# A hybrid diffusion layer on one core: the transfer that zeroes the result rows is asked for three slices of w_in later

## The chip, the core and the metric

The kernel runs on one core of a Trainium2 chip. The metric is the device time of one execution in microseconds (us), and the figure compared is the median of several executions. In what follows TensorE (PE in rows) multiplies matrices and has its own weight loads (PEld), VectorE is DVE, ScalarE is ACT, GpSimd is POOL, and SyncE is SP, which does nothing here but ask for transfers (SPq is its queue, POOLq that of GpSimd).

## What is computed

One layer over two request groups that share the weights: 128 context tokens and 512 latent tokens, 640 rows of 1024 in all. In the reference:

```python
xn = rmsnorm(x, norm_mix_g) * (1 + sc1) + sh1
m, s_f, s_b = mixer(xn, w_in, conv_w, w_out, a_fwd, a_bwd, s_f0, s_b0, is_grid)
x = x + g1 * m
xn = rmsnorm(x, norm_ffn_g) * (1 + sc2) + sh2
x = x + g2 * hier_moe(xn, w_rg, b_rg, w_re, b_re, w1, w3, w2)
```

The six vectors of sh, sc and g come from silu(c) @ w_ada + b_ada (12 slices of 512 columns). The mixer projects with w_in (1024 x 3584, 7 slices of 512 columns), runs a gated convolution over three of its parts and a two-way retention over four, and projects with w_out. The mixture chooses one of 4 groups and 2 of its 8 experts for each row; 32 experts of 3 MB each are read in full. The final norms of both groups are outputs too.

## The kernel before

Each engine has one program, written in order by hand, and they meet at semaphores.

**Weights.** A ring of four large slots in SBUF takes, one after another, the *items* of a list: item 0 to 3 are four slices of w_ada, items 4 to 10 the seven slices of w_in, items 11 to 18 the other eight slices of w_ada, 19 and 20 the halves of w_out; after them the slots hold experts. Each item is 2 MB. SyncE asks for them in a loop over the items (lines 589 to 608), all on one queue. `released` makes it wait ahead of each until what stood in the slot has been used. So the order of transfers is the order in which they stand in that loop.

**Result rows.** The experts' results go to a tensor `half_rows` in HBM (`expert_out_rows` in rows; 2560 rows of 512 float32, 5.24 MB) by indirect transfers, much later. Rows that no expert writes must be zero, so one transfer (lines 600 to 604) writes zeros over all of it, from one zeroed strip `zeros` of SBUF that VectorE clears at the start. ScalarE waits for its end (`rows_zeroed`, line 1049) before its first copy into `modrow`, which lies where the strip lies; GpSimd waits for it ahead of the first results (line 855). After item ADA_FIRST + 3 = 7 SyncE asks for the gate and up weights of one expert that has a place of its own, `extra` (lines 605 to 608).

**The projection with w_in.** The slices are used in quarters, called *pieces*. For precision each weight piece is split into a high and a low part: ScalarE makes `w_hi` (lines 932 and 940), GpSimd makes `w_lo` = w - w_hi (lines 748 and 753), and TensorE multiplies three combinations (lines 1227, 1228, 1229). Both buffers are double. TensorE waits for `w_lo` of a piece before it begins with it (lines 1267 and 1288), and ScalarE may overwrite a `w_hi` once TensorE has finished the piece two before (`used_up`), so in a steady state it starts one piece each time that TensorE ends one.

**GpSimd's small transfers.** Between its pieces GpSimd asks for small tables on its own queue: at piece 4 the rope table and three rows of convolution taps (lines 757 to 760), at piece 5 the router's two weight matrices and two bias rows (lines 762 to 767), at piece 6 two states (lines 770 and 772). It does nothing else while it asks.

The pieces of the first three slices are 0 to 11 (the first three of them as six half-pieces), those of the slice n are 4n to 4n + 3. Item 9 is slice 5, whose first piece is 20.

Of the kernel before, what the change touches and what calls it, by code (L numbers as in the profile page):

```python
# [32 lines left out]
ADA_FIRST = 4  # L33
# [105 lines left out]
def layer(nc, a, y_prompt, y_sample, new_f, new_b):  # L139
# [8 lines left out]
    with ExitStack() as ctx:  # L148
# [250 lines left out]
        def slot_of(item):  # L399
            return SLOTS[item]  # L400
# [9 lines left out]
        def wide(item):  # L410
            if SLOTS[item] is None:
                return ada_second
            return ring[:, slot_of(item), 0:KT * SL].rearrange("p (k n) -> p k n", k=KT)
# [63 lines left out]
        def w_gate(s):  # L477

            if s == EXTRA:
                return extra[:, 0:KT * DE].rearrange("p (k n) -> p k n", k=KT)  # L480
            lo = 3 * D if s == RING else 0
            return expert_slot(s)[:, lo:lo + KT * DE].rearrange("p (k n) -> p k n", k=KT)
# [44 lines left out]
        def released(eng, slot, item):  # L527

            before = [n for n in range(item) if SLOTS[n] == slot]
            if not before:  # L530
                return
            kind, s = items[before[-1]]
            if item == FIRST_EXPERT_ITEM:
                eng.wait_ge(wout_mm, 2 * NT - 1 + (slot in (2, 3)))
            elif slot == 3 and len(before) == 1:

                eng.wait_ge(proj_mm, proj_groups(N_IN))
            elif kind == "ada":
                eng.wait_ge(mod_mm, s + 1)
            elif kind == "in":  # L540

                eng.wait_ge(w_lo_ready, 4 * (s + 1) + 3)
            else:
                eng.wait_ge(wout_mm, 2 * NT - 1 + s)
# [5 lines left out]
        def _(sp):  # L550
# [38 lines left out]
            for n, (kind, s) in enumerate(items):  # L589
                if n <= ADA_FIRST:  # L590
                    continue
                released(sp, slot_of(n), n)
                if kind == "ada":
                    src = ada_v[:, :, SL * s:SL * s + SL]
                elif kind == "in":
                    src = win_v[:, :, SL * IN_ORDER[s]:SL * IN_ORDER[s] + SL]
                else:
                    src = wout_v[:, :, SL * s:SL * s + SL]
                sp.dma_start(wide(n), src).then_inc(ring_in[slot_of(n)], 16)
                if n == ADA_FIRST + 2:  # L600
                    sp.wait_ge(cs_zero, 2)
                    sp.dma_start(half_rows.rearrange("(p r) n -> p r n", p=P),
                                 zeros.rearrange("p (a n) -> p a n", a=1).broadcast_to([P, 2 * 2 * TOK // P, SL])
                                 ).then_inc(rows_zeroed, 16)
                if n == ADA_FIRST + 3:
                    sp.dma_start(w_gate(EXTRA), gv[ONCE]).then_inc(ring_in[EXTRA], 16)
                    sp.dma_start(extra[:, KT * DE:].rearrange("p (k n) -> p k n", n=DE), uv[ONCE][:, 0:EXTRA_UP, :]
                                 ).then_inc(ring_in[EXTRA], 16)
# [1782 lines left out]
```

## Time and profile before

| | |
|---|---|
| median of 3 executions | 659.01 us (657.94 to 659.53) |
| the profiled execution | 655.93 us |
| its span, first to last instruction | 654.1 us |
| TensorE busy | 596.0 us (91%) |
| VectorE, ScalarE, GpSimd busy | 324.0, 154.0, 154.6 us |
| moved by DMA | 188.42 MB, mean 288 GB/s |
| mean granted TensorE clock | 0.981 |

The profiled execution was 1.83 us longer than its span, which is what lies around the first and the last instruction. Times in rows are counted from the first instruction. "Landing" of a transfer is the time from its issue until its semaphore tells that all of it is there. A row of a timeline gives start, duration, engine, line and operation, and in brackets how long the engine had stood idle and what it waited for.

### The profile page before, as it was taken

To read this page: it belongs to the slowest core of one execution; us is meant where nothing else is said; L and a number is where in the kernel's file an instruction comes from. 1 tells how busy PE (TensorE), PEld (TensorE's weight loads), DVE (VectorE), ACT (ScalarE), POOL (GpSimd) and SP (SyncE) were. 2 spreads that over 40 slices of the span, in tenths; PEclk is the share of its full clock that TensorE was granted. 3 is DMA by queue.
4 is the path that set the end of the run, shared out by engine and by line. 5 is a ranking of instruction groups with operands and counts; after the bars stand their busy time and mean duration, and the time that the engine had idled before them with its cause. 6 is when DMAs were issued, how large, how long until landed. Compare 5 with 4: busy or idle time off the path is not lost.

```text
span 654.1 us, 9020 instructions
## 1 busy us (share of the span) xinstructions
PE 596.0 (91%) x3679; PEld 424.6 (65%) x3679; DVE 324.0 (50%) x650; ACT 154.0 (24%) x298; POOL 154.6 (24%) x125
## 2 busy tenths in 40 slices
PE   3699999999999999999999799999999887978875
PEld 3579999988888876744688696555555444444421
DVE  1443117826070235746976864455456755334347
ACT  5235522113222223336221111101101000100123
POOL 0041652343342300012720011222212211111200
PEclk9989999999999999999999879999999999899999
DMA  7989950303213049987962989999999999999984
GB/s 268 386 318 369 361 166 1 129 0 129 85 45 129 0 158 375 379 303 252 369 194 97 362 319 381 416 420 416 420 417 416 421 418 416 421 419 417 406 339 186
DMA packets 53453, 188.42 MB, mean 288 GB/s; under 512 B 6001, under 2 KB 6185, under 8 KB 42273
## 3 DMA queue, kind: packets, MB, share of 16 engines
q1 hardware_dynamic: 45176, 166.33, 65.6%
q0 software_dynamic: 7264, 18.86, 7.8%
q10 hardware_dynamic: 968, 2.63, 1.1%
q8 instruction: 30, 0.49, 0.3%
q14 instruction: 15, 0.11, 0.0%
HBM read 172.28 MB, written 21.79 MB: 297 GB/s over the span
## 4 chain that ended last, share of the span: by engine, by line
PE 65%; DMA 18%; DVE 6%; SPq 5%; issue 2%; ACT 2%; POOL 1%; DVEq 0%; POOLq 0%; ACTq 0%
DMA ring<-in_w_up_e 12%; PE bank L1227 11%; PE bank L1228 11%; PE bank L1229 11%; PE bank L1581 8%; PE bank L1601 4%; PE bank L1186 3%; SPq L564 2%; PE bank L1443 2%; PE bank L1526 2%; DMA x<-in_x_sample 2%; PE bank L1573 1%; SPq L570 1%; DMA arena_cd<-expert_in_rows,idx 1%; PE bank L1463 1%
## 5 line engine op out<-in xcount | busy, mean ns | idle before, releaser
L1581 PE MATMUL bank<-ring,arena_ab 128*64 128x256 f32 x336 | 79.8, 392 | 11.6 <-DMA ring<-in_w_up_e 11.1
L753 POOL TENSOR_TENSOR w_lo<-ring,w_hi 128x1024 fp32r<-128x1024 f32 x25 | 61.3, 2453 | 107.7 <-ACT w_hi L940 107.6
L1585 PE MATMUL bank<-ring,arena_ab 128*64 128x256 f32 x336 | 79.8, 392 | 0.0
L1581 PEld LDWEIGHTS bank<-ring,arena_ab 128*64 128x64 f32 x336 | 46.6, 141 | 46.1 <-DMA ring<-in_w_up_e 17.5
L1751 DVE TENSOR_TENSOR arena_ab<-arena_ab,bank 64x256 f32<-64x256 f32 x32 | 19.4, 607 | 105.3 <-ACT arena_ab L1123 105.3
L1227 PE MATMUL bank<-arena_ab_r,w_hi 128*128 128x320 f32 x192 | 62.0, 323 | 4.1 <-DVE xn_lo L1751 2.9
L1227 PE MATMUL bank<-w_hi,arena_ab_r 128*128 128x512 f32 x160 | 63.3, 396 | 0.0
L861 POOL DMA_INDIRECT expert_out_rows<-arena_ab,row_out x31 | 31.5, 1017 | 133.3 <-DVE arena_ab L1751 127.5
L1228 PE MATMUL bank<-w_lo,arena_ab_r 128*128 128x512 f32 x160 | 62.9, 393 | 0.0
L1229 PE MATMUL bank<-w_hi,xn_lo 128*128 128x512 f32 x160 | 62.8, 392 | 0.0
L1228 PE MATMUL bank<-xn_lo,w_hi 128*128 128x320 f32 x192 | 59.8, 311 | 0.0
L1229 PE MATMUL bank<-arena_ab_r,w_lo 128*128 128x320 f32 x192 | 59.5, 310 | 0.0
L1123 ACT ACTIVATE arena_ab<-bank 64x256 f32<-64x256 f32 x32 | 12.0, 376 | 192.7 <-PE bank L1585 192.7
L940 ACT ACTIVATE w_hi<-ring 128x1024 fp32r<-128x1024 f32 x25 | 26.5, 1061 | 115.4 <-PE bank L1229 115.4
L1585 PEld LDWEIGHTS bank<-ring,arena_ab 128*64 128x64 f32 x336 | 46.6, 141 | 0.0
L1227 PEld LDWEIGHTS bank<-arena_ab_r,w_hi 128*128 128x128 f32 x192 | 36.7, 191 | 7.4 <-issue 5.0
L1601 PE MATMUL bank<-ring,arena_ab 128*64 128x512 f32 x168 | 40.7, 605 | 0.7 <-ACT arena_ab L1127 0.7
L1229 PEld LDWEIGHTS bank<-arena_ab_r,w_lo 128*128 128x128 f32 x192 | 36.9, 192 | 0.0
L1228 PEld LDWEIGHTS bank<-xn_lo,w_hi 128*128 128x128 f32 x192 | 36.8, 192 | 0.0
L1229 PEld LDWEIGHTS bank<-w_hi,xn_lo 128*128 128x128 f32 x160 | 30.0, 188 | 7.2
L1228 PEld LDWEIGHTS bank<-w_lo,arena_ab_r 128*128 128x128 f32 x160 | 30.1, 188 | 6.7
L1227 PEld LDWEIGHTS bank<-w_hi,arena_ab_r 128*128 128x128 f32 x160 | 30.1, 188 | 6.6
(319 smaller groups left out, 1105.0 us busy)
## 6 DMA issues: line engine op xcount, KB each, us to landing
ring<-in_w_ada SPq DMA_DIRECT2D x11, 2048.0 KB, 12.6
ring<-in_w_down_e SPq DMA_DIRECT2D x21, 1024.0 KB, 24.1
ring<-in_w_gate_e SPq DMA_DIRECT2D x21, 1024.0 KB, 21.1
ring<-in_w_up_e SPq DMA_DIRECT2D x21, 1024.0 KB, 24.0
ring<-in_w_in SPq DMA_DIRECT2D x6, 2048.0 KB, 8.8
arena_ab<-in_w_down_e SPq DMA_DIRECT2D x15, 512.0 KB, 24.6
expert_out_rows<-ring SPq DMA_DIRECT2D x1, 5120.0 KB, 22.0
x<-in_w_gate_e SPq DMA_DIRECT2D x5, 1024.0 KB, 26.1
```

The lines of the kernel that those rows point to most:

```text
L564: sp.dma_start(w_gate(s), gate_src).then_inc(ring_in[s], 16)
L753: pool.tensor_tensor(as_piece(w_lo[p_ % 2], p_), piece_of(w, p_), as_piece(w_hi[p_ % 2], p_), ALU.subtract).then_inc(w_lo_ready, 1)
L861: pool.indirect_dma_start(half_rows, bass.IndirectOffsetOnAxis(ap=column, axis=0), ysb[:, p_, :], None, bounds_check=2 * 2 * TOK - 1, oob_ ...
L940: act.activation(as_piece(w_hi[piece % 2], piece), piece_of(w, piece), ACT.Copy).then_inc(w_hi_ready, 1)
L1186: last = pe.matmul(out[32 * j:32 * j + 32, :], cs[:, kt, :], w[:, kt, :], start=(kt < 4), stop=(kt >= 4))
L1227: pe.matmul(out, lhs[0], rhs[0], start=start, stop=False)
L1228: pe.matmul(out, lhs[0], rhs[1], start=False, stop=False)
L1229: return pe.matmul(out, lhs[1], rhs[0], start=False, stop=stop)
L1581: pe.matmul(bank[2 + p_][0:BLK, 0:DE], lhs, w_gate(s)[:, kt, :], start=(kt == 0), stop=(kt == KT - 1))
L1585: last = pe.matmul(bank[2 + p_][BLK:2 * BLK, 0:DE], lhs, up_rows(s, kt), start=(kt == 0), stop=(kt == KT - 1))
L1601: last = pe.matmul(bank[6 + p_][BLK * half:BLK * half + BLK, :], hidT[:, p_, c, :], down_half(s, c, half), start=(c == 0), stop=(c == 1))
L1751: return dve.tensor_tensor(out, in0, in1, op)
```

## The change

```diff
--- before.py
+++ after.py
@@ -597,7 +597,7 @@
                 else:
                     src = wout_v[:, :, SL * s:SL * s + SL]
                 sp.dma_start(wide(n), src).then_inc(ring_in[slot_of(n)], 16)
-                if n == ADA_FIRST + 2:
+                if n == ADA_FIRST + 5:
                     sp.wait_ge(cs_zero, 2)
                     sp.dma_start(half_rows.rearrange("(p r) n -> p r n", p=P),
                                  zeros.rearrange("p (a n) -> p a n", a=1).broadcast_to([P, 2 * 2 * TOK // P, SL])
```

The transfer of zeros (line 602) is asked for after item 9 instead of after item 6. The programs of the other four engines are the same, instruction by instruction. On SyncE's queue, around the items of w_in, this is the difference (minus: the kernel before; plus: the changed one):

```order
@@ -16,9 +16,10 @@
 L584 DMA arena_ab<-in_c_early 128x768
 L599 DMA ring<-in_w_in 128x8x512 [waits mod_mm] x2
-L602 DMA expert_out_rows<-ring 2560x1x512 [waits cs_zero]
 L599 DMA ring<-in_w_in 128x8x512 [waits w_lo_ready]
 L606 DMA extra<-in_w_gate_e 128x2048
 L607 DMA extra<-in_w_up_e 128x1536
-L599 DMA ring<-in_w_in 128x8x512 [waits w_lo_ready] x3
+L599 DMA ring<-in_w_in 128x8x512 [waits w_lo_ready] x2
+L602 DMA expert_out_rows<-ring 2560x1x512 [waits cs_zero]
+L599 DMA ring<-in_w_in 128x8x512 [waits w_lo_ready]
 L599 DMA ring<-in_w_ada 128x8x512 [waits w_lo_ready] x3
```

The zeros now stand behind the last slice but one of w_in. Item 7, the two transfers into `extra`, and items 8 and 9 have moved ahead of them.

## Rows read from the trace of the kernel before

**Rows 1.** The page: its first line.

```profile
span 654.1 us, 9020 instructions
```

**Rows 2.** Waits of TensorE from 40 to 240 us: total, times, longest.

```profile
PE bank L1227 <- POOL w_lo L753: 1.1, 1, 1.1
```

**Rows 3.** Timeline of TensorE, the start after that wait.

```profile
86.48 0.41 PE L1227 MATMUL bank<-arena_ab_r,w_hi 128*128 128x320 f32 x1 [1.08 <-POOL w_lo L753]
```

**Rows 4.** Timeline of ScalarE: three starts of w_hi in a row, 78 to 94 us.

```profile
78.39 1.06 ACT L940 ACTIVATE w_hi<-ring 128x1024 fp32r<-128x1024 f32 x1 [2.28 <-PE bank L1229]
...
85.43 1.06 ACT L940 ACTIVATE w_hi<-ring 128x1024 fp32r<-128x1024 f32 x1 [3.38 <-PE bank L1229]
...
93.83 1.06 ACT L940 ACTIVATE w_hi<-ring 128x1024 fp32r<-128x1024 f32 x1 [6.17 <-PE bank L1229]
```

**Rows 5.** The chain that ended last, 76 to 87 us: start, us, what.

```profile
76.64 0.55 POOL b_router L766
77.19 6.29 issue
83.47 0.54 POOL b_router L767
84.03 2.40 POOL w_lo L753
86.48 0.41 PE bank L1227
```

**Rows 6.** Transfers by source: KB each, us from issue to landing.

```profile
expert_out_rows<-ring SPq DMA_DIRECT2D x1, 5120.0 KB, 22.0
...
ring<-in_state_ret_fwd POOLq DMA_DIRECT2D x1, 256.0 KB, 4.4
...
b_router<-in_b_router_group POOLq DMA_DIRECT2D x1, 2.0 KB, 6.5
b_router<-in_b_router_expert POOLq DMA_DIRECT2D x1, 16.0 KB, 3.0
```

**Rows 7.** Windows: length; busy PE, PEld, DVE, ACT, POOL; clock, DMA share, GB/s.

```profile
60.84:70.00 9.16, 9.16 (x65) 9.16 (x64) 0.00 (x0) 2.44 (x5) 4.55 (x5) 1.00 1.05 405
...
77.19:82.00 4.81, 4.81 (x34) 4.81 (x34) 0.89 (x2) 3.58 (x6) 0.00 (x0) 1.00 0.96 310
82.00:83.47 1.47, 1.47 (x12) 1.47 (x11) 0.00 (x0) 0.05 (x1) 0.00 (x0) 1.00 0.07 24
...
126.00:146.00 20.00, 20.00 (x96) 16.79 (x95) 6.99 (x9) 3.18 (x3) 7.03 (x3) 1.00 0.00 0
```

**Rows 8.** SyncE's queue, 48 to 150 us: start, us, line, transfer.

```profile
48.49 0.59 SPq L602 DMA_DIRECT2D expert_out_rows<-ring  x1
60.84 0.44 SPq L599 DMA_DIRECT2D ring<-in_w_in  x1
...
90.33 56.52 SPq L599 DMA_DIRECT2D ring<-in_w_in  x3
```

**Rows 9.** Line 599: issue of item 7 with its landing, then of item 9.

```profile
L599 SPq DMA_DIRECT2D ring<-in_w_in x1: 441/441/441, 60.8 to 60.8; - x1
...
DMA to landing us min/median/max: 17.2/17.2/17.2
...
L599 SPq DMA_DIRECT2D ring<-in_w_in x1: 379/379/379, 118.5 to 118.5; - x1
...
DMA to landing us min/median/max: 7.8/7.8/7.8
```

**Rows 10.** Timeline of ScalarE: first piece of item 9, first copy into modrow.

```profile
177.58 1.06 ACT L940 ACTIVATE w_hi<-ring 128x1024 fp32r<-128x1024 f32 x1 [5.87 <-PE bank L1229]
...
266.53 0.58 ACT L1051 ACTIVATE ring<-bank 34x512 f32<-34x512 f32 x1
```

**Rows 11.** Windows again, after the projections, where the granted clock is below 1.

```profile
372.00:378.00 6.00, 5.05 (x27) 4.62 (x24) 5.73 (x13) 1.95 (x4) 2.27 (x3) 0.57 1.00 422
378.00:388.00 10.00, 10.00 (x59) 9.93 (x57) 7.18 (x37) 2.20 (x4) 0.98 (x1) 0.75 0.79 292
```

## The prediction

> **What bounds the kernel now.** I read the page first, then TensorE's waits in the stretch where the moved transfer runs, then the chain there, and only then the queues. The span is 654.1 us [rows 1]; the profiled execution took 655.93, so 1.83 us lie around it. From 40 to 240 us, where TensorE does the projection with w_in, it waits once for more than a trifle: 1.1 us, for a low part of a weight piece that GpSimd makes [rows 2]. It starts again at 86.48 after 1.08 us of idling [rows 3], so the piece before had ended at 85.40. A transfer cannot gain more in this stretch than what such waits hold, because all the rest of it is TensorE's own work.
>
> What this wait cost in all is better read from ScalarE, which starts a high part each time that TensorE ends a piece. Its starts lie 85.43 - 78.39 = 7.04 us apart, and the next 93.83 - 85.43 = 8.40 [rows 4]. The difference, **1.36 us**, is the loss, with the refilling of TensorE beside the idle time.
>
> The chain says why GpSimd was late. It asks for the bias row of the group router at 76.64, stands still for 6.29 us in which it waits for nothing that the profile names ("issue"), asks for the second bias row at 83.47, begins the low part at 84.03, and needs 2.40 us for it; TensorE starts 0.05 us later [rows 5]. The stop ends 0.33 us after the last of GpSimd's earlier transfers has landed: 76.64 + 6.5 = 83.14 [rows 5, 6]. I take it that GpSimd has no room to ask for another transfer until earlier ones are done. And those were slow because the DMA engines were full: their share is 1.05 from 60.84 to 70 and still 0.96 from 77.19 to 82, then it falls to 0.07 [rows 7]. The second bias row, asked for when they had gone idle, landed in 3.0 us, and a state of 256 KB in 4.4 [rows 6].
>
> Part of what filled the DMA engines is the transfer of zeros: 5.24 MB, asked for at 48.49 and landed 22.0 us later, at 70.5 [rows 6, 8]. Item 7 was asked for at 60.84 behind it, and took 17.2 us, where item 9, with an empty queue ahead of it, took 7.8 [rows 8, 9]. So the zeros held back all that came after by **9.4 us**; the other way to see it, 70.5 - 60.84, gives 9.7.
>
> **The change, part by part.** It moves one transfer on SyncE's queue and adds or removes no instruction on any other.
>
> *Taken from the old place.* The queue of item 7 and of the two transfers into the extra slot is empty some 9.4 us earlier, at 82.0 - 9.4 = 72.6 instead of 82.0. GpSimd's router transfers are asked for around 76, so they find idle engines. Their landing is not in the trace for that case. The bounds are 3.0 us (a small row, nothing beside it) and 4.4 us (256 KB, behind another state) [rows 6]; the router matrices ahead of the bias row make me take the upper one. Then GpSimd goes on at 76.64 + 4.4 + 0.33 = 81.37, is done with asking 0.56 us later at 81.93, and has the low part at 84.33. TensorE needs it at 85.40, so 1.07 us are to spare, and at the lower bound 2.47. The wait goes as a whole, unless the last landing takes over 5.4 us. Term: **-1.36 us**. The bounds of this term are -1.36 (TensorE has no other wait there) and 0 (the landing stays at 6.5).
>
> While GpSimd stood still, VectorE was busy for 0.89 us of 4.81, and for nothing in the 1.47 us after [rows 7]. The Trainium skill (SBUF — State Buffer, "SBUF: two separate sides") has another reason for a GpSimd that does not get its transfers out: VectorE, in a mode in which it holds the port pair that they share, keeps GpSimd from writing descriptors. By that rule the stop would have nothing to do with the zeros and the sum would be 0. The trace speaks against it here with these 0.89 us of 6.29.
>
> *SyncE's own time.* The issue takes 0.59 us [rows 8] and moves from 48.49, where SyncE next waits for item 7's slot until 60.84, to about 119, where it next waits for item 10's slot until about 146.5 (the third issue of the row that ends at 90.33 + 56.52 = 146.85, less the 0.38 that an issue takes [rows 8, 9]). Both waits hide it: 0. Without that cover it would cost its 0.59 us on item 10, which nobody waits for. The wait for the cleared strip was fulfilled in the first microseconds: 0.
>
> *Added at the new place.* The zeros stand behind item 9, which is asked for at 118.5 and lands at 126.3 [rows 9]. From 126 to 146 the DMA engines do nothing at all [rows 7]. 5.24 MB at 405 GB/s [rows 7] take 12.9 us, so the zeros end near 139; with the old landing of 22.0 us they would end at 141. Item 10 at 146.5 finds an empty queue either way. No transfer of GpSimd is asked for in that stretch (its small tables are all out by piece 6). Item 9, should the zeros slow it although they stand behind, is first cast at 177.58 [rows 10], 51 us after it lands. The waiters for the zeros come later still: the first copy into the strip runs at 266.53 [rows 10], 125 us after 141. So: 0.
>
> *Does traffic slow the engines' own work there?* The low part took 2.40 us in the full stretch [rows 5], and ScalarE's high part 1.06 at 78.39 with full DMA engines and 1.06 at 177.58 without them [rows 4, 10]. So: 0.
>
> *Does the gain live on to the end?* Everything from 86.48 on starts by TensorE's progress: the slots come free by it, and the experts' weights are asked for as slots come free. No transfer or table that is asked for earlier ends a wait later, so I let the whole 1.36 us pass on.
>
> **The sum.** 655.93 - 1.36 = 654.57 for the profiled execution. That one stood 3.08 us below the median of the three shown, 659.01; against the median the forecast is 659.01 - 1.36 = **657.65 us** (-0.21%). About 0.3%, 1.97 us, is what a measurement of this kernel can tell from no change, and the forecast is below that.
>
> **The rivals.**
>
> *A: the stop stays.* GpSimd's 6.29 us are its own (the small pieces of the router matrices, or VectorE's work beside it) and the wait of TensorE remains. For it: the stop is called "issue" and has no named releaser [rows 5]. Against: the landing of 3.0 us when the engines had gone idle, beside 6.5 before. It would give 659.0, or something between where the landing comes down only in part. Chance 0.15. It is also the time that the page of the Trainium skill named above would lead to.
>
> *B: slower by the clock.* From 372 to 378 us TensorE's granted clock is 0.57 and from 378 to 388 it is 0.75 [rows 11]. Between the levels 2.4 and 1.2 GHz that makes 0.86 x 6 + 0.50 x 10 = 10.2 us at 1.2 GHz, in a stretch in which TensorE stands idle for 0.95 of 6 us. All of it arrives 1.36 us earlier; should it stay at 1.2 GHz for as long again, 10.2 us of work would take 5.1 us more, and the time would be 657.65 + 5.1 = 662.8. It decides from 2 x (1.36 + 1.97) = 6.7 us more at the lower level. Against it: the idle time there comes from the same chain and moves with it. Chance 0.06.
>
> *C: faster by the clock.* The same stretch could be spared its 10.2 us at 1.2 GHz: 657.65 - 5.1 = 652.5. Chance 0.05, for the same reason.
>
> That the change does not do what it says can be left out: the order of SyncE's queue shows the move and no other engine's program differs.
>
> **How the numbers follow.** The forecast has 0.74, A 0.15, B 0.06, C 0.05. The three executions lie 1.59 us apart. The range goes from the forecast less this spread, 656.06, say 656.0, to A plus somewhat over half of it, say 660.0; the far ends of B and C and a part of the spread are outside. For the signs: C is faster by over 0.3%; of the forecast's 0.74 about a quarter, 0.19, would be measured past 1.97 us though 1.36 is meant, since medians scatter by some tenths; so 0.24 faster. B and a little of A make 0.07 slower. The rest, 0.69, is within 0.3%.
>
> **What would show it.** In the changed profile item 7 should land in about 8 us instead of 17.2; the group's bias row in 3 to 4.4 instead of 6.5; GpSimd's "issue" time after line 766 should be at most 4.9 us, and more likely under 4.2; TensorE should have no wait for line 753; and ScalarE's starts should lie 7.04 us apart all the way from 57 to 130. The zeros should be issued near 118 and land by 141, ahead of item 10. Everything from 94 on should stand 1.36 us earlier. I am wrong if the stop at line 766 keeps its length, if it shows up again at another of GpSimd's transfers (the states at line 770 are next, asked for 7 us ahead of need), or if the stretch around 372 gives back or takes more than the 1.36 us.

## The result, and the profile after

| | before | changed |
|---|---|---|
| median of 6 executions | 659.08 us (657.84 to 660.11) | 655.01 us (653.56 to 656.64) |
| profiled execution | 655.93 us | 655.16 us |
| span | 654.1 us | 652.7 us |

The ratio is 0.9941, with a 95% interval from 0.9922 to 0.996: 4.07 us faster, where 1.36 was forecast, and below the range that began at 656.0. The spans of the two profiled executions differ by 1.4 us. One execution of the kernel before in a later session, 694.11 us at a mean granted clock of 0.836, belongs to a slower state and is left out of all that follows. So there are two questions: is the mechanism the one that was forecast, and where do the other 2.7 us come from?

The queue of SyncE in the changed kernel (start, us, line, transfer) has the zeros at 117.66, and from 61 us on it is no longer held up at `extra`: the issue for w_gate takes 0.58 us, where it had taken 6.21. Item 7, asked for at 60.9, landed in 9.2 us instead of 17.2, and the zeros landed 21.8 us after their issue, at 139.5.

```profile
41.69 19.60 SPq L599 DMA_DIRECT2D ring<-in_w_in  x3
61.33 0.58 SPq L606 DMA_DIRECT2D extra<-in_w_gate_e  x1
61.95 0.43 SPq L607 DMA_DIRECT2D extra<-in_w_up_e  x1
89.09 28.53 SPq L599 DMA_DIRECT2D ring<-in_w_in  x2
117.66 0.59 SPq L602 DMA_DIRECT2D expert_out_rows<-ring  x1
145.20 0.37 SPq L599 DMA_DIRECT2D ring<-in_w_in  x1
```

The windows of the changed kernel answer to [rows 7]. Between 70 and 82 us the DMA engines now have room (share 0.56, then 0.16, where it was 1.08 and then 0.96), the zeros fill the gap from 126 to 139 that was empty, and after 139 the engines rest until item 10.

```profile
70.00:77.19 7.19, 7.19 (x51) 7.19 (x50) 1.91 (x8) 4.69 (x7) 5.35 (x6) 1.00 0.56 206
77.19:82.00 4.81, 4.81 (x35) 4.81 (x34) 0.89 (x2) 3.49 (x6) 1.97 (x3) 1.00 0.16 31
...
126.00:139.00 13.00, 13.00 (x62) 10.87 (x61) 5.79 (x7) 2.12 (x2) 5.08 (x2) 1.00 0.97 377
139.00:145.00 6.00, 6.00 (x28) 4.88 (x27) 0.00 (x0) 1.06 (x1) 2.23 (x1) 1.00 0.00 0
```

The bias row of the group router landed 3.0 us after its issue (6.5 before [rows 6]), here as the first and last line on line 766. In the timeline of GpSimd the stop behind it is 2.82 us, where it was 6.29 [rows 5], and the low part starts at 80.65.

```profile
L766 POOL DMA_DIRECT2D b_router<-in_b_router_group x1: 559/559/559, 76.7 to 76.7; - x1
...
DMA to landing us min/median/max: 3.0/3.0/3.0
```

```profile
76.71 0.56 POOL L766 DMA_DIRECT2D b_router<-in_b_router_group  x1
80.09 0.54 POOL L767 DMA_DIRECT2D b_router<-in_b_router_expert  x1 [2.82 <-issue]
80.65 2.41 POOL L753 TENSOR_TENSOR w_lo<-ring,w_hi 128x1024 fp32r<-128x1024 f32 x1
```

TensorE has no wait between 40 and 240 us, and ScalarE's starts, which answer to [rows 4], are 7.04 us apart throughout:

```profile
78.48 1.06 ACT L940 ACTIVATE w_hi<-ring 128x1024 fp32r<-128x1024 f32 x1 [2.29 <-PE bank L1229]
85.52 1.06 ACT L940 ACTIVATE w_hi<-ring 128x1024 fp32r<-128x1024 f32 x1 [3.38 <-PE bank L1229]
92.56 1.06 ACT L940 ACTIVATE w_hi<-ring 128x1024 fp32r<-128x1024 f32 x1 [4.81 <-PE bank L1229]
```

92.56 instead of 93.83 is 1.27 us; the second profile was already 0.09 late at 78.48, so the wait gave back 1.36. What follows keeps it: the last w_hi starts at 225.7 where it was 227.0. So the mechanism and the size of the forecast are in the profile; the surplus is not. The experiments ask for both.

### The profile page after: what moved, and what is told of

It reads as the page before. It is cut to its first block, busy times and chain, and to the rows that moved or that the text cites. A ratio compares the mean times of both kernels' runs of the same rounds, so it can differ in the third digit from the quotient of the medians.

```text
span 652.7 us, 9020 instructions
## 1 busy us (share of the span) xinstructions
PE 595.6 (91%) x3679; PEld 424.8 (65%) x3679; DVE 323.7 (50%) x650; ACT 154.0 (24%) x298; POOL 154.7 (24%) x125
## 4 chain that ended last, share of the span: by engine, by line
PE 72%; DMA 16%; DVE 6%; SPq 2%; ACT 2%; issue 1%; DVEq 0%; POOLq 0%; ACTq 0%
DMA ring<-in_w_up_e 12%; PE bank L1227 12%; PE bank L1228 11%; PE bank L1229 11%; PE bank L1581 10%; PE bank L1601 5%; PE bank L1443 3%; PE bank L1186 3%; SPq L564 2%; PE bank L1203 2%; PE bank L1526 2%; PE bank L1573 2%; DMA arena_cd<-expert_in_rows,idx 1%; PE bank L1463 1%; PE bank L1281 1%; PE bank L1706 1%
## 5 line engine op out<-in xcount | busy, mean ns | idle before, releaser
L1581 PE MATMUL bank<-ring,arena_ab 128*64 128x256 f32 x336 | 78.1, 386 | 12.4 <-DMA ring<-in_w_up_e 12.0
L1585 PE MATMUL bank<-ring,arena_ab 128*64 128x256 f32 x336 | 78.1, 386 | 0.0
L1581 PEld LDWEIGHTS bank<-ring,arena_ab 128*64 128x64 f32 x336 | 45.9, 139 | 45.7 <-DMA ring<-in_w_up_e 18.0
L1585 PEld LDWEIGHTS bank<-ring,arena_ab 128*64 128x64 f32 x336 | 45.9, 139 | 0.0
## 6 DMA issues: line engine op xcount, KB each, us to landing
expert_out_rows<-ring SPq DMA_DIRECT2D x1, 5120.0 KB, 21.8
```

What stands on the lines that cost most here:

```text
L1581: pe.matmul(bank[2 + p_][0:BLK, 0:DE], lhs, w_gate(s)[:, kt, :], start=(kt == 0), stop=(kt == KT - 1))
L1585: last = pe.matmul(bank[2 + p_][BLK:2 * BLK, 0:DE], lhs, up_rows(s, kt), start=(kt == 0), stop=(kt == KT - 1))
```

## The experiments

I had two theories. **P**: the change is worth the 1.36 us of the wait; what the first comparison showed beyond it came with its executions. **S**: in usual executions GpSimd's stop is longer than in the first profile, and the change saves it all. A rival **R** to both: the stop is GpSimd's own and not one of room in the DMA engines. All ratios are to the kernel before on the same chip, with their 95% intervals.

**e1, e8, e15: the kernel before, unchanged**, built again in three sessions.

> The kernel before, unchanged: what does a second profiled execution show, and does its time stand near the median of about 659 or near the 655.9 of the first profile? Theory S (stall): in an ordinary execution GpSimd's stop behind the zeros is longer than the 6.3 us of the first profile, or a second one follows it, so that TensorE waits for line 753 for 3 to 4 us in all and the span is near 657. Theory P (profile luck): the stop costs TensorE 1.1 to 1.4 us as in the first profile, and the other 3 us of a usual execution lie elsewhere (clock, expert weights), with a wait of 1.1 us at line 753 again. Timed: same as before, within 0.2%.

> The kernel before, a third build: what two equal kernels differ by in such a comparison, and a third profile. Theory P: ratio 1.000 with an interval of some 0.2 to 0.3%, the wait at line 753 at 1.1 to 1.3 us again, and differences from the other two profiles of the same kernel of over 1 us after 370, as large as the whole effect of the change. Theory S: a wait at line 753 of over 2 us in this one.

> The kernel before once more, in the same session: 1.000 within 0.2%. If it is off by 0.2% or more, then that much of any single ratio here is not the change's. Its profile again has TensorE's wait at line 753 of 1.1 to 1.4 us, and differs from the other profiles of the same kernel only where the granted clock fell.

Ratios 1.0009 (0.9978 to 1.0041), 1.0005 (0.9978 to 1.0032) and 0.9998 (0.9978 to 1.0018). The waits of TensorE from 40 to 240 us, in the order e1, e15 (e8 has one of 1.4):

```profile
PE bank L1227 <- POOL w_lo L753: 1.3, 1, 1.3
```

```profile
PE bank L1227 <- POOL w_lo L753: 1.0, 1, 1.0
```

With the first profile that makes four, 1.0 to 1.4 us. Read from the starts of w_hi around it, as in [rows 4], the wait cost 1.5, 1.7 and 1.3 us in e1, e8 and e15. This speaks against S: no usual execution with a stop of several microseconds more was seen. The spans of the four, though, are 654.1, 652.8, 654.8 and 656.1 us: equal kernels, 3.3 us apart.

**e5, e10, e12, e14: the changed kernel, unchanged.**

> The changed kernel, unchanged, timed a second time. Theory P (the change is worth the 1.36 us of the wait at line 753, -0.21%; what the first comparison showed beyond it came with the executions): ratio near 0.998, and a profile whose milestones lie 1.36 us earlier than before's from 94 to 240 us and scatter by a microsecond or more after 370. Theory S (more than the wait is gained, -0.6%): ratio 0.994 again.

> The changed kernel, timed a third time. Theory P: ratio 0.998 within 0.2%, and milestones up to 310 us as in the other two profiles of it within 0.2 us. If the first comparison (0.9941) belongs to a chip and not to its few executions, this one may show it again on another chip: 0.994.

> The changed kernel, timed a fourth time, beside the third: how far two equal kernels of one session differ. Theory P: 0.998 within 0.2%; and beyond 370 us another profile that differs from the third by some tenths to 3 us, with the granted clock of 372 to 388 us as one source.

> The changed kernel, a fifth comparison. Theory P: 0.998 within 0.2%. If the surplus of the first comparison comes back with a chip or a session: 0.994 to 0.996.

| | median | before in the same session | ratio | 95% interval |
|---|---|---|---|---|
| first comparison | 655.01 | 659.08 | 0.9941 | 0.9922 to 0.996 |
| e5 | 656.38 | 657.68 | 0.9977 | 0.9956 to 0.9998 |
| e10 | 656.94 | 657.67 | 0.9988 | 0.9965 to 1.0012 |
| e12 | 656.18 | 657.67 | 0.9981 | 0.9956 to 1.0005 |
| e14 | 656.79 | 657.5 | 0.9986 | 0.9964 to 1.0007 |

The four later ones have 12 executions each against 29 to 35, and average 0.9983, which is -0.17% or 1.1 us; the forecast was -0.21%. One by one they can hardly be told from no change (only the interval of e5 lies below 1, and e10 and e12 share their executions of the kernel before). Taken together they can: the 48 executions have a median of 656.5 us, the 169 of the kernel before in all later sessions one of 657.7, and the difference of 1.2 us has an interval from 0.5 to 1.8 us (found by drawing samples anew from the recorded times). The first had 6 against 6, its interval lies apart from their average, and it did not come back. What is shared by equal kernels, and what is not, is seen in their profiles. Here are the first and the last start of w_hi (line 940) and of the squares ahead of the router (line 1110), for e1 and e8 (before), then e5 and e10 (changed):

```profile
L940 ACT ACTIVATE w_hi<-ring x25: 1057/1062/1063, 57.5 to 227.4; 128x1024 fp32r<-128x1024 f32 x25
L1110 ACT ACTIVATE arena_cd<-x x5: 1057/1057/1058, 311.3 to 372.8; 128x1024 f32<-128x1024 f32 x5
```

```profile
L940 ACT ACTIVATE w_hi<-ring x25: 1057/1062/1063, 57.4 to 227.5; 128x1024 fp32r<-128x1024 f32 x25
L1110 ACT ACTIVATE arena_cd<-x x5: 1056/1057/1057, 311.4 to 372.8; 128x1024 f32<-128x1024 f32 x5
```

```profile
L940 ACT ACTIVATE w_hi<-ring x25: 1059/1062/1063, 57.4 to 225.8; 128x1024 fp32r<-128x1024 f32 x25
L1110 ACT ACTIVATE arena_cd<-x x5: 1055/1057/1058, 309.8 to 371.2; 128x1024 f32<-128x1024 f32 x5
```

```profile
L940 ACT ACTIVATE w_hi<-ring x25: 1059/1062/1063, 57.4 to 225.8; 128x1024 fp32r<-128x1024 f32 x25
L1110 ACT ACTIVATE arena_cd<-x x5: 1056/1057/1057, 309.8 to 372.7; 128x1024 f32<-128x1024 f32 x5
```

Over all nine profiles, the last w_hi starts at 227.0 to 227.5 us in the kernel before and at 225.7 to 225.9 in the changed one, the first square at 311.3 to 311.5 and at 309.7 to 309.8. The change moves the square by 1.5 to 1.8 us, where the wait at line 753 cost 1.3 to 1.7. Then e10 loses 1.5 us that e5 does not. The windows of TensorE there, e5 first and e10 second, show where (clock is the third number from the end):

```profile
338.00:340.00 2.00, 2.00 (x10) 1.63 (x9) 1.69 (x3) 0.21 (x1) 1.35 (x2) 1.00 0.91 322
340.00:342.00 2.00, 2.00 (x10) 1.60 (x9) 1.79 (x10) 0.00 (x0) 0.56 (x1) 1.00 0.84 334
```

```profile
338.00:340.00 2.00, 2.00 (x7) 1.53 (x6) 1.70 (x3) 0.20 (x1) 1.30 (x2) 0.50 0.95 340
340.00:342.00 2.00, 2.00 (x7) 1.61 (x6) 1.79 (x10) 0.00 (x0) 0.56 (x1) 0.65 0.80 322
```

In e10 the granted clock is 0.50 from 338 to 340 (1.2 GHz instead of 2.4) and partly so for the next two, and 7 products start where 10 did. TensorE was busy all through both windows in both, and idle for 0.23 of the 4 us before them in both. The fall is not e10's alone, nor the changed kernel's: in e14, e2, e4, e7 and e11 the clock is below 0.7 in one or both of these windows, and in e15, the kernel before, from 340 to 344, so it is there in 7 of the 17 profiles:

```profile
340.00:342.00 2.00, 2.00 (x7) 1.56 (x6) 1.83 (x2) 0.10 (x1) 1.06 (x1) 0.53 0.93 338
342.00:344.00 2.00, 2.00 (x7) 1.55 (x6) 1.79 (x11) 0.00 (x0) 0.56 (x1) 0.62 0.81 324
```

Of the same kind is the stretch from 372 to 378, where the clock was 0.50 in e5 and 0.51 in e10 but 1.00 in e12 and, with the kernel before, 0.57 in the first profile and 1.00 in e1. Where it stayed at 1.00 in e12, 1.6 us had been gained soon after: the same start of ScalarE (line 1123) lies at 422.4 us in the first changed profile, at 422.5 in e5 and at 420.8 in e12. And e5 and the first changed profile, 3.0 us apart in span, differ by 1.7 us in a fall near the end; here the window from 642 to 644 us, first changed profile and e5:

```profile
642.00:644.00 2.00, 2.00 (x7) 0.66 (x7) 1.78 (x4) 0.15 (x1) 0.00 (x0) 1.00 0.41 166
642.00:644.00 2.00, 2.00 (x4) 0.93 (x3) 1.28 (x2) 0.76 (x4) 0.00 (x0) 0.50 0.61 248
```

So falls of the clock in single executions, worth 1.5 to 1.7 us each, make a large part of the scatter of equal kernels; the other 1.3 us between these two profiles were not traced. An effect of 1.36 us is about one such fall.

**e6: the zeros stay, GpSimd's router tables go to piece 7.** The stop is avoided without the change.

```diff
-                if p_ == 5:
+                if p_ == 7:
                     pool.dma_start(w_router[:, :, 0:GROUPS],
```

> The kernel before with the zeros at their old place, and the four router tables asked for at piece 7 instead of 5: at about 89 us, when the DMA engines have gone idle, and early enough for VectorE, which at piece 9 waited 8 us for them. Theory P: the wait at line 753 goes, the last w_hi starts at 225.7 instead of 227.0, ratio 0.998. Theory S: the same place in the profile, ratio 0.998 to 0.994. If room in the DMA engines at the stop is not the cause, the wait at line 753 stays or comes back at piece 7.

Ratio 0.998 (0.9958 to 1.0002), no wait of TensorE from 40 to 240, last w_hi at 225.8, as in the changed kernel. GpSimd asks for the four tables with no stop:

```profile
89.06 0.91 POOL L762 DMA_DIRECT2D w_router<-in_w_router_group  x1
89.97 0.89 POOL L764 DMA_DIRECT2D w_router<-in_w_router_expert  x1
90.85 0.56 POOL L766 DMA_DIRECT2D b_router<-in_b_router_group  x1
91.40 0.54 POOL L767 DMA_DIRECT2D b_router<-in_b_router_expert  x1
```

So what the change gains is this stop and nothing else that the profile can tell: taken away by another means, it gives the same milestones.

My expectation had these tables find idle DMA engines. They did not: item 8 was on its way beside them (DMA share 0.84 from 89 to 97 us), and they landed in 6.2 to 6.7 us, as slowly as at the old place. Here the group's bias row, first and last line on line 766:

```profile
L766 POOL DMA_DIRECT2D b_router<-in_b_router_group x1: 559/559/559, 90.8 to 90.8; - x1
...
DMA to landing us min/median/max: 6.2/6.2/6.2
```

So a slow landing alone makes no stop. Rival R is right in one half: a stop of GpSimd's own is there in the changed kernel too, 2.82 us beside nearly empty engines. It is wrong in the other: traffic sets how long the stop lasts, 6.29 against 2.82 us with the same program on GpSimd.

**e2: the same tables at piece 9, and e4: both edits.** (`p_ == 9` in place of 7; e4 with the zeros behind item 9.)

> The kernel before with the zeros at their old place, but GpSimd asks for the four router tables at piece 9 instead of piece 5, when the DMA engines are idle. Theory S: this alone takes away all of the stop, and so all that the change gained: 655 (-4 us). Theory P: only the 1.36 us of the wait go, 657.7. Rival R (room in the DMA engines at another place): no gain from this at all, 659.

> The changed kernel (zeros behind item 9) with the router tables at piece 9 as well. Theories S and P: there is nothing left to gain at the stop, so it equals the changed kernel, 655.0. If the changed kernel still lost something at the shorter stop of 2.8 us in usual executions, this one is faster by that.

Ratios 0.9988 (0.9964 to 1.0013) and 0.999 (0.9962 to 1.0018). Both theories missed a price: in e2 VectorE waits for these tables with all small ones behind one semaphore,

```profile
DVE arena_cd L1847 <- DMA b_router<-in_b_router_expert: 8.0, 1, 8.0
```

its convolution starts 8 us late, TensorE then waits 0.5 us for it, and the last w_hi comes at 226.5. GpSimd had no stop at this place either, with its tables landing in 2.6 to 3.1 us. A table asked for two pieces later than in e6 gives about half of the gain back; that is why e6 has piece 7.

**e7: the zeros one place further**, behind item 10 (`n == ADA_FIRST + 6`).

> The zeros one place further still, behind the last slice of w_in (issue near 145, landed near 170, the next item is asked for at 173). Theory P: as the changed kernel, last w_hi at 225.7 and ratio 0.998, since only their absence at 48 to 84 us counts. Theory S: 0.994. A place effect of the new spot would make it differ from the changed kernel.

Ratio 0.9981 (0.996 to 1.0003), last w_hi at 225.8. The new place itself is worth nothing; the old one being free is.

**e3: the zeros one place later**, behind item 7 and ahead of `extra` (`n == ADA_FIRST + 3`).

> The zeros one place later, behind item 7 and ahead of the two transfers into the extra slot: item 7 lands early, but the backlog at GpSimd's router transfers is as large as before or larger (zeros asked for at 61 instead of 48: 5.24 MB at 405 GB/s, backlog until about 85 us or later). Theory S: the stop grows, TensorE waits 3 to 6 us at line 753, and the time is 659 to 663. Theory P: the same growth in the profile, since both share this mechanism; a time below 658 would speak against both.

Ratio 0.9994 (0.9969 to 1.0019). The stop grew to 7.09 us, the wait of TensorE to 1.9, and the last w_hi came at 227.9. The direction was right in the profile, but a backlog that starts 13 us later lengthened the stop by 0.8 us only. The median, 657.91, missed: 659 to 663 was expected, and a time below 658 was to speak against both theories. It is below by less than the scatter, but the profile speaks against what both shared, a stop that lasts until the backlog is gone: the stop ended at 84.4 us and the zeros landed at 86.0. e9 tests that.

**e9: a second transfer of zeros at the old place.**

```diff
                     sp.wait_ge(cs_zero, 2)
+                    sp.dma_start(spare_rows.rearrange("(p r) n -> p r n", p=P),
+                                 zeros.rearrange("p (a n) -> p a n", a=1).broadcast_to([P, 2 * 2 * TOK // P, SL])
+                                 ).then_inc(rows_zeroed, 16)
                     sp.dma_start(half_rows.rearrange("(p r) n -> p r n", p=P),
```

(The two waits on rows_zeroed ask for 32. Line numbers are 4 higher.)

> The kernel before, with a second transfer of zeros of the same size (into a tensor that nothing reads) ahead of the first, at the old place. Theory P: 5.24 MB at about 405 GB/s put the end of the backlog 12.9 us later, GpSimd's stop at line 766 grows from 6.3 to about 18 to 19 us, TensorE's wait at line 753 from 1.1 to about 13, and all of it reaches the end: 670 (+12 us, ratio 1.018). Theory S makes no other number here. Rival R (the stop is GpSimd's own): the stop stays at 6.3 us and the time at 657.8. If the gain of the change were lost on the way to the end by the experts' weights, the time would grow by clearly less than the wait.

Here my picture of the queue fell. The ratio is 1.0028 (1.0005 to 1.0051), about 1.8 us slower, not 12. The timeline of GpSimd has a stop of 7.50 us instead of 6.29, and the matrix of the expert router, first and last line on line 768, landed in 6.9 us, at 83.1, though the old zeros, which SyncE had asked for at 50.5, landed only at 86.1 and the engines were full until about 100. TensorE's wait grew from 1.1 to 2.3 us:

```profile
85.10 0.54 POOL L771 DMA_DIRECT2D b_router<-in_b_router_expert  x1 [7.50 <-issue]
```

```profile
L768 POOL DMA_DIRECT2D w_router<-in_w_router_expert x1: 884/884/884, 76.2 to 76.2; - x1
...
DMA to landing us min/median/max: 6.9/6.9/6.9
```

```profile
84.00:90.00 6.00, 3.73 (x26) 3.47 (x25) 0.89 (x2) 2.22 (x5) 4.87 (x5) 1.00 1.08 334
90.00:100.00 10.00, 10.00 (x70) 10.00 (x70) 0.88 (x2) 2.23 (x5) 4.30 (x2) 1.00 1.01 381
```

GpSimd's transfers are not queued behind SyncE's. They share the engines with them: the router's first three transfers take about 3 us when nothing else runs (the changed kernel, e2) and 6.5 to 7.7 when the other queue is full, with one transfer of zeros in it or with two. The others of GpSimd grew a little more in e9, the rows of taps from 6.8 to 8.5 us at most. The Trainium skill (DMA: Bandwidth & Descriptors, "Queues, rings and completion order") says that a DMA engine goes round the queues that have work for it, a packet at a time; by that rule these landings do not depend on the length of the other queue, and the trace agrees in the main, 6.9 us for the matrix with a second transfer of zeros in it and 6.7 without, the bias row 7.7 and 6.5. SyncE's own transfers do queue up: the zeros themselves landed after 35.6 us, behind the spare ones.

**e11: the second zeros at the new place** (the changed kernel with the same insertion).

> The changed kernel with the second transfer of zeros as well, both behind item 9. They are asked for at 117.7, end near 126 + 2 x 12.9 = 152, and make item 10 (asked for at 145) land near 160, 44 us ahead of its need at 204. Theory P: no effect on the changed kernel, ratio 0.998 to before; the cover of the new place holds double the load. A hidden price of the new place (traffic that slows TensorE, VectorE or GpSimd) would show at double size here: last w_hi later than 225.8.

Ratio 0.9981 (0.9959 to 1.0004), last w_hi at 225.8. Item 10 landed in 13.2 us instead of 8.9, at 158.5, some 45 us before its need. The cover of the new place holds double the load.

**e13: only the second bias row goes to piece 7**, the zeros at their old place.

```diff
-                    pool.dma_start(b_router[:, GROUPS:], a["b_router_expert"].partition_broadcast(P)).then_inc(small_in, 16)
+                if p_ == 7:
+                    pool.dma_start(b_router[:, GROUPS:], a["b_router_expert"].partition_broadcast(P)).then_inc(small_in, 16)
```

> The kernel before with the zeros at their old place; only the last of the four router tables, the second bias row, is asked for at piece 7 instead of 5. Room theory (GpSimd can't ask while too many of its own transfers are unfinished): the stop moves from ahead of the second bias row to ahead of the first state, until 83.5, behind the low part of piece 6, which then starts at 79.5; the next low part is not needed before 92, so TensorE has no wait at line 753, the last w_hi starts at 225.8, ratio 0.998. Table theory (the stop belongs to that table): no stop at all at piece 5 or 6. In both the time is that of the changed kernel; the stop's place tells them apart.

The stop moved, as the room theory said: the low part of piece 6 starts on time, and then GpSimd stands still ahead of the first state until 83.96. TensorE has no wait, the last w_hi is at 225.8, the ratio 0.9987 (0.9963 to 1.001).

```profile
76.74 0.56 POOL L766 DMA_DIRECT2D b_router<-in_b_router_group  x1
79.65 2.39 POOL L753 TENSOR_TENSOR w_lo<-ring,w_hi 128x1024 fp32r<-128x1024 f32 x1 [2.35 <-ACT w_hi L941]
83.96 0.77 POOL L771 DMA_DIRECT2D ring<-in_state_ret_bwd  x1 [1.92 <-issue]
```

So the stop belongs to the place in the sequence and not to a table: it is the eighth transfer from the rope table on that is held, whichever it is, and it goes out 0.33 to 0.42 us after the last of the seven before it has landed, in every profile with a stop that was looked at (the first of each kernel, e3, e9, e13). What runs out is not shown. In the first profile four of the seven (the rope table and the taps) had landed when the stop began, and three were unfinished. In e6 and e2 the same three were unfinished when the second bias row was asked for, and there was no stop. That GpSimd lacks room, and that this room comes back only when all seven are done, would fit; a larger room was not tried.

## Why the prediction was right or wrong

*The bound.* Right. From 40 to 240 us TensorE waited once, for line 753, in all four profiles of the kernel before, and never in five of the changed one.

*The size of the term.* Right: -1.36 us, seen as 7.04 instead of 8.40 between two starts. The last landing was 3.0 us and not the 4.4 that I took, so TensorE had more to spare; that changes nothing in the term. The other three profiles of the kernel before have 1.3 to 1.7 us for it.

*The cause of the late landings.* Right that the zeros made the stop long (it is 2.82 us without them, and e7 shows that only their absence at the old place counts), wrong in how. I had the small transfers wait for the backlog to drain, "9.4 us" of it. e9 put a second transfer of zeros into it, and the last landing grew from 6.5 to 7.7. What the change gave them is engines that they need not share. The 9.4 was too high besides: it was 17.2 less 7.8 for item 9 alone, and item 9 landed in 9.0 to 9.1 us in the other three profiles of the kernel before. That the sum survived is luck in this step: in both pictures the engines have room at 76 us. Nor is the stop explained by "no room until earlier ones are done" alone, as e6 and e2 show.

*The rule of the Trainium skill on VectorE and GpSimd's port*, priced at no gain: the stop shrank from 6.29 to 2.82 us with VectorE's work the same (0.89 us busy in that window, before and after). It was not the reason here.

*The new place.* Right, and shown at double the load by e11. Item 9 landed in 9.4 us where the first profile had 7.8, though the zeros stand behind it; but with the kernel before it took 9.0 to 9.1 in e1, e8 and e15, and with the changed one 9.1 to 9.3 in the later four, so this is no price of the new place. It is needed 50 us later.

*To the end.* The gain lived on to 310 us in each profile, and the later comparisons hold it at the end (average -0.17%, 1.2 us with an interval from 0.5 to 1.8).

*The step that failed* is the last one, from the sum to the number: "against the median the forecast is 659.01 - 1.36", with "the three executions lie 1.59 us apart" as the scatter in the range. The first comparison gave 655.01, 1.0 us below the range, and a gain of 4.07. Sessions with 29 to 35 executions put the kernel before at 657.5 to 657.8, not 659.0, and comparisons of 12 the changed one at 656.2 to 656.9, inside the range; single executions of the kernel before lay between 654.6 and 664.4, those of the changed one between 653.2 and 659.9. So the term that was mis-sized is the scatter of what was to be measured: 1.59 us, where single executions spread over 6.7 us or more and the first comparison came out 1.5 us below the 656.5 of the later ones. A warning stood in the numbers that I had: the profiled execution was 3.08 us below a median of three that spanned 1.59. It should have told me that single executions differ by more than the three did, and that the range must reach as far down as that execution, 655.93 - 1.36 = 654.6. I wrote the 3.08 down and carried the median on.

*What stays open.* The surplus of the first comparison, 2.7 us, did not come back in four others. A clock that fell less often in those six executions than in the six of the kernel before would do it, and two such falls would be enough; but none of them has a profile except one of the changed kernel, so this is argued and not shown. What is on record speaks for a part at most. The mean granted clock of the six changed executions is 0.980, against 0.977 in the 48 later ones, and among those 48 a clock higher by 0.001 goes with a time shorter by 0.2 us; that makes some 0.6 of the 1.5 us (an estimate). For the six of the kernel before no clock is on record. Nor is chance alone a good account: six executions drawn from the 48, against six drawn from the 169, gain 4.07 us or more in fewer than one draw in 100. Something that belonged to that comparison, its chip for instance, which is not on record, is not excluded; chips 11, 12 and 14 did not show it. Rivals B and C had the right place in the clock, at 372 to 388 us and at 338 as well, but as scatter of equal kernels and not as an effect of the change; a spared fall there gave 1.6 us (e12) and not the 5.1 that C priced.

## What to carry to other kernels

A large transfer without a deadline belongs where the DMA engines rest, and its price at a bad place is not only its own queue: small transfers of another queue take twice as long beside it (6.5 against 3.0 us here), and the engine that asks for them may stand still with compute work behind. Look for "issue" on an engine that mixes transfers with work on the path. Before a number is forecast within a few tenths of a per cent, look at how far the profiled execution stands from the median; that distance is the least scatter that the range has to hold.

## What the runs showed of the hardware

- GpSimd's eighth small transfer from the rope table on was held until the seven before it had landed: 6.29 us with full engines, 2.82 with nearly empty ones, and it went out 0.33 to 0.42 us after the last landing. The stop moved to the next transfer when one was taken out (e13), and was gone when the router's transfers were asked for later (e6, e2), though three were unfinished there as well. What room runs out is not shown.
- Beside a full queue of SyncE, the router's transfers on GpSimd's queue land in 6.5 to 7.7 us, alone in 2.6 to 3.0; doubling the zeros in SyncE's queue changed their landings by -0.5 to +1.2 us (e9).
- TensorE's granted clock fell to about half, 1.2 GHz, for some 3 us near 340 us in 7 of 17 profiles, of both kernels, and cost 1.5 us (e10 against e5). TensorE had been idle for 0.23 of the 4 us before, with the fall (e10) as without it (e5). Equal kernels had spans from 652.8 to 656.1 us (before) and 652.7 to 656.8 us (changed).
